# One activation table set, named once per layer, ahead of the attention of the first two layers

## What was changed

One call is put into `mix2_act`, between the fence of the stage and the first copies: it names a set of ScalarE's function tables that holds the exponential and the logarithm. The activations, their order and their waits are the same. In the words of the change the set is loaded once per layer.

```diff
@@ -998,6 +998,7 @@
             act.wait_ge(s["ring_in"], ring_no[use] + 1)
             return ring_bank(use)
 
+        nc.scalar.preload_act_table_set("natural_log_exp_and_others")
         for i, t in enumerate(QK_ORDER):
             nc.scalar.activation(tile(qk_hi, t), tile(heads_t, t), ACT.Copy).then_inc(s["split_hi"], 1)
         nc.scalar.activation(kc_hi[:], kc_t[:], ACT.Copy).then_inc(s["split_hi"], 1)
```

## The computation

```python
def masked_softmax(s, mask):
    s = jnp.where(mask, s.astype(jnp.float32), -jnp.inf)
    m = jnp.max(s, axis=-1, keepdims=True)
    m = jnp.where(jnp.isfinite(m), m, 0.0)
    p = jnp.exp(s - m)
    den = jnp.sum(p, axis=-1, keepdims=True)
    return p / jnp.where(den > 0, den, 1.0)

def stick_breaking_attention(q, k, v):
    """q, k, v: (B, S, H, d). A[t,s] = sigmoid(z_ts) * prod_{s<j<t} (1 - sigmoid(z_tj)), s < t."""
...
    def block(i):
        q0 = i * Q_BLOCK
        qb = lax.dynamic_slice_in_dim(q, q0, Q_BLOCK, axis=1)
        z = jnp.einsum('bthd,bhsd->bhts', qb, kh).astype(jnp.float32) * scale
        t_pos = q0 + jnp.arange(Q_BLOCK)
        past = s_pos[None, :] < t_pos[:, None]
        log_1m = jnp.where(past, jax.nn.log_sigmoid(-z), 0.0)
        tail = lax.cumsum(log_1m, axis=3, reverse=True) - log_1m
        w = jnp.where(past, jnp.exp(jax.nn.log_sigmoid(z) + tail), 0.0)
        return jnp.einsum('bhts,bhsd->bthd', w.astype(v.dtype), vh)
```

## Baseline

| | before |
|---|---|
| time, median of 3 runs | 3876.34 us (3874.94 to 3876.9) |
| the profiled execution: its time, its span | 3864.4 us, 3862.8 us |
| PE busy | 3694.2 us (96%) |
| DVE busy | 1947.5 us (50%) |
| ACT busy | 1520.3 us (39%) |
| granted TensorE clock, mean of the span | 0.954 of full speed |
| first attention stage | from about 566 us to about 775 us of the span |
| second attention stage | from about 2105 us |

### One profiled run, no edit

One profiled execution on the slowest core, in us unless ns is written; L12 is line 12 of the kernel. 1 busy time (PEld: TensorE's weight loads), 2 busy tenths in 40 slices (PEclk: granted clock), 3 DMA queues, 4 the chain that ended last, 5 costly groups with the idle time before them and its releaser, 6 DMA issues.

```text
span 3862.8 us, 48690 instructions
## 1 busy us (share of the span) xinstructions
PE 3694.2 (96%) x17516; PEld 2948.0 (76%) x17516; DVE 1947.5 (50%) x3253; ACT 1520.3 (39%) x2217; POOL 141.2 (4%) x133
## 2 busy tenths in 40 slices
PE   8999978899999999999878999999999998999998
PEld 6888865578888888888755688888887876878886
DVE  4443465745544344433657544544378764434443
ACT  4432245544344234422456443443233334324431
POOL 0000000000100000000000001000000001010001
PEclk9999988899999999999879999999999987989999
DMA  3223330022232322233210122322322210312232
GB/s 130 93 98 109 101 118 1 1 81 89 92 103 93 105 97 95 98 105 108 82 42 1 60 92 83 107 98 98 114 94 83 75 42 28 103 66 87 98 99 70
DMA packets 89166, 322.37 MB, mean 83 GB/s; under 512 B 10640, under 2 KB 10896, under 8 KB 89033
## 3 DMA queue, kind: packets, MB, share of 16 engines
q1 hardware_dynamic: 84384, 304.35, 23.6%
q0 software_dynamic: 3840, 13.17, 1.0%
q10 hardware_dynamic: 808, 3.07, 0.2%
HBM read 318.40 MB, written 10.02 MB: 85 GB/s over the span
## 4 chain that ended last, share of the span: by engine, by line
PE 49%; PEld 32%; issue 10%; DVE 5%; ACT 3%; PEldq 1%; POOLq 0%; DMA 0%; POOL 0%; DVEq 0%; ACTq 0%
PE bank L253 12%; PE bank L255 12%; PE bank L254 12%; PEld bank L255 11%; PEld bank L253 11%; PEld bank L254 10%; PE bank L1378 2%; PE bank L1405 2%; PE bank L847 1%; PE bank L867 1%; PE bank L1394 1%; DVE val L1532 1%; PE bank L838 1%; PE bank L877 1%; PE bank L939 1%
## 5 line engine op out<-in xcount | busy, mean ns | idle before, releaser
L249 DVE TENSOR_TENSOR unit_lo<-unit_raw,unit_hi 128x1024 fp32r<-128x1024 f32 x572 | 700.8, 1227 | 836.5 <-ACT unit_hi L244 827.7
L253 PE MATMUL bank<-h_hi,unit_hi 128*128 128x512 f32 x2688 | 1066.2, 397 | 22.1 <-DVE unit_lo L249 13.1
L255 PE MATMUL bank<-h_hi,unit_lo 128*128 128x512 f32 x2688 | 1057.3, 393 | 0.0
L254 PE MATMUL bank<-h_lo,unit_hi 128*128 128x512 f32 x2688 | 1057.1, 393 | 0.0
L244 ACT ACTIVATE unit_hi<-unit_raw 128x1024 fp32r<-128x1024 f32 x572 | 600.9, 1052 | 394.0 <-PE bank L255 380.4
L253 PEld LDWEIGHTS bank<-h_hi,unit_hi 128*128 128x128 f32 x2688 | 511.6, 190 | 134.8 <-DVE unit_lo L249 14.5
L255 PEld LDWEIGHTS bank<-h_hi,unit_lo 128*128 128x128 f32 x2688 | 511.0, 190 | 108.4
L254 PEld LDWEIGHTS bank<-h_lo,unit_hi 128*128 128x128 f32 x2688 | 511.4, 190 | 106.7 <-issue 1.7
L253 PE MATMUL bank<-act_hi,unit_hi 128*128 128x512 f32 x880 | 346.9, 394 | 0.0
L255 PE MATMUL bank<-act_hi,unit_lo 128*128 128x512 f32 x880 | 345.0, 392 | 0.0
L254 PE MATMUL bank<-act_lo,unit_hi 128*128 128x512 f32 x880 | 341.6, 388 | 0.0
(11 more groups left out here) (276 smaller groups left out, 4360.2 us busy)
## 6 DMA issues: line engine op xcount, KB each, us to landing
unit_raw<-in_units SPq DMA_DIRECT2D x572, 512.0 KB, 3.3
bias_rows<-bias_once POOLq DMA_DIRECT2D x2, 3840.0 KB, 16.6
bias_t<-bias_rows POOLq DMA_DIRECT2D x16, 256.0 KB, 3.2
x<-in_x SPq DMA_DIRECT2D x4, 512.0 KB, 8.0
out_x<-x SPq DMA_DIRECT2D x8, 256.0 KB, 2.0
mixer_gains<-in_mixer_gains ACTq DMA_DIRECT2D x2, 736.0 KB, 5.4
mixer_constants<-in_mixer_constants ACTq DMA_DIRECT2D x2, 560.0 KB, 3.8
bias_t<-bias_rows POOLq DMA_DIRECT2D x8, 128.0 KB, 2.6
```

The lines of the kernel that those rows point to most:

```text
L249: nc.vector.tensor_tensor(w_lo[u % SLOTS][:], raw[u % SLOTS][:], w_hi[u % SLOTS][:].bitcast(F32), ALU.subtract).then_inc(unit_lo, 1)
L253: nc.tensor.matmul(out_ap, w_h, r_h, start=first, stop=False)
L254: nc.tensor.matmul(out_ap, w_h, r_l, start=False, stop=False)
L255: return nc.tensor.matmul(out_ap, w_l, r_h, start=False, stop=last)
```

## Measured

Run time stayed within half a per cent, down by 0.34%.

| | before | after |
|---|---|---|
| median of 8 runs each | 3868.09 us (3862.3 to 3876.9) | 3857.9 us (3848.09 to 3860.57) |
| ratio of the times, 95% interval | | 0.9966 [0.9952, 0.998] |
| the profiled execution: its time, its span | 3864.4 us, 3862.8 us | 3848.09 us, 3846.5 us |
| ACT busy | 1520.3 us | 1498.0 us |
| PE busy | 3694.2 us | 3700.8 us |

By the ratio the kernel became faster by 0.34% (0.2% to 0.48%), which is 13 us of 3868; the two medians alone differ by 10.2 us. The forecast was 22.5 us off 3876.34 us, the median of three runs, which gave 3854 us.

The account below looks back on a forecast made before the run. TensorE was taken to bound the whole span, but ACT's table loads the place of the change. From 3876.34 us, 20.5 us off for loads, 2 us back for DVE and 4 us off for the clock gave 3854 us, range 3841 to 3862 us.

Parts of the forecast that it names:

- first step: Attention stages: with one set for the exponential and Ln, 16 of ACT's 18 table loads go, 20.5 us off.
- second step: The other two loads move from the first exponential to the stage's start, ahead of the copies; counted as even.
- third step: Fourth block's stretch: DVE, busy 26.5 of 30 us, may become the limit; 2 us taken back over both layers.
- fourth step: Eight stalls around Ln, shorter by 2.6 us, may let PE's clock fall less: 4 us off in all.

## Review

### Why the prediction was right in direction and range, and too high in size

The main cause of the measured 13 us is the 16 table loads that the change took away around Ln. Each pair of loads, one ahead of Ln and one ahead of the exponential behind it, stood between PE and the exponential that it waited for. With them gone, the way on ACT from the Abs of a stick-breaking head, by Exp and Ln, to PE's transposes behind the next exponential fell from 7.47 to 4.63 us in the first block and by about 2.84 us in every other block where PE had stood waiting. With one load of each pair put back alone, that way grew by 1.43 us again. An attention stage with a mean granted clock of 0.84 took 238.25 us before and 228.0 us after, and PE's idle time in it fell by those 10.3 us, from 32.8 to 22.5 us; with the eight loads put back it was 27.0 us. In the kernel's time these eight loads cost 7.5 us (+-1.4) at an equal granted clock, though the plain median of those runs lay under the changed kernel's, as they had a higher clock.

That the measured 3857.9 us lies in the range of 3841 to 3862 us is in part luck. The forecast started from 3876.34 us, the median of three runs, and eight runs of the same kernel had a median of 3868.09 us. The measured 0.34% off the first of these would be 3863 us, just outside.

The prediction's first step, that 16 of 18 loads go and that they lie on the path, held, and it put them at 1.283 us each, 20.5 us in all. At the stall a pair was worth 2.84 us and not 2.57, 22.7 us for the eight. For this pair of functions the Trainium skill (ScalarE: Activation LUTs, section "Table sets: the hidden batching unit") says that the set natural_log_exp_and_others serves exp and ln with one load, and this trace agrees: one load per layer is left. That page puts a change of set at about 2.66 us, 1283 ns of load and about 1380 ns of drain (section "What ACT_TABLE_LOAD costs"). Here the load measured 1.283 us too, but the two changes of set around Ln lengthened the way by 2.84 us together, where twice the page's figure would be 5.3 us (an estimate). The measurement decides here.

The second step counted the two loads that stay as even. It missed: the old place, ahead of the first exponential, was free, as the first copy is followed by the first Abs 16.5 us later with or without it; the new place, between the fence and the copies, puts 1.29 us ahead of the copies in each layer, and PE's first scores waited 4.4 us in place of 3.1. With the load moved ahead of the fence ACT had it done while it waited for PE, and the scores' wait was 3.1 us again; the kernel's time (1.3 us less, +-1.7) couldn't tell whether the end moved as well. These 2.6 us put the expected gain near 20 us, an estimate: 8 blocks of 2.84 us less 2.6 us. Two stages at 0.84 give 20.5 us.

The third step gave 2 us to DVE, which was to become the limit in the fourth block. The traces don't show it. Where the clock was the same, the fourth block's way from Abs to the transposes shrank by 2.84 us as well, and the stretch from that Abs to the stage's end by 3.33 us.

The fourth step is the one that failed by most. It said that shorter stalls would let the clock fall less, worth 4 us. In the two stages with a mean clock of 0.84 the time at the granted clock of 0.50, added up from its stretches, did fall, from 77.8 to 71.0 us, but PE's busy time was 205.5 us in both, so its work went no faster for it. Over the runs, the mean granted clock was 0.9506 in 41 before and 0.9503 in 20 after.

And the clock takes a part of the gain away instead, for a reason that the prediction had not seen: where PE is at its lower level (granted clock 0.50), it can be so slow that it is the limit itself, and ACT's loads are hidden behind it. In one run of the kernel before, PE was busy for 12.21 of 12.21 us behind the fourth block's Abs, with both loads in that stretch, while at 0.79 it was busy for 7.51 of 12.20 us. From that Abs to the stage's end, with PE at the lower level and busy throughout the first part of it in both kernels, it took 57.3 us before and 57.2 us after: 0.16 us won, against 3.33 us where the clock was mostly high.

Over all runs, at an equal mean clock, the change is worth 13.8 us (+-1.0), some 6 us under the 20 that the stages give. About 4 of these 6 us can be put down to the measure, by an estimate: with the two stages 10.3 us shorter each, and 6.8 us of that less at the low clock, the mean clock of the whole span would be higher by 0.0015 with everything else the same, and at 2.6 us per 0.001 the comparison at an equal clock counts 4 us of the gain as clock. The other 2 us are less than the 3.2 us that one block loses with its loads hidden. The plain means of the same runs, 3871.6 and 3858.3 us, are 13.3 us apart as well, so the changed kernel's runs had more low clock than this estimate expects of them. Whether that is chance isn't known.

What stays open: only profiled runs show the stages, so how often a block's stall falls into a low stretch isn't known. Nor is it known why the runs with the eight loads put back, and those with the load ahead of the fence, had a higher mean clock (0.9550 and 0.9547) than the changed kernel's (0.9503); if an edit of this kind moves the clock by itself, that is a part of its effect which a comparison at an equal clock leaves out. What sets the place and length of the low-clock stretches in this stage wasn't tried; a run that keeps PE busy through the stalls would be the next one.

### What to carry to other kernels

A table load is worth its duration only where the engine that waits for it would otherwise be ready; look in the trace for stretches in which that engine is itself the limit, at its lower clock above all. When a switch of table set is taken away, the one load that stays is best put where ScalarE waits for something else: behind the fence it held up the copies by 1.29 us here, ahead of it by nothing, though the kernel's time was too noisy to show the difference. And where runs scatter by more than the effect, read each time beside its granted clock: here the kernel with eight loads put back had a median 10.7 us *under* that of the changed kernel, and was 7.5 us slower at an equal clock. The mean clock is not a neutral yardstick, though, as idle time that is taken away at the low clock raises it. The idle time of the waiting engine, in stages of like clock (32.8, 27.0 and 22.5 us here with both loads, one and none), is the cleaner measure.

### What the runs showed of the hardware

The mean granted clock of TensorE went from 0.944 to 0.958 between runs of the same kernel on one core, and by a fitted line each 0.001 was 2.6 us of this kernel's time, up to 32 us between runs of the kernel before. Within one run the same instructions took 246.04 us in the first layer and 238.25 us in the second, with a granted clock of 0.76 and 0.84. PE was busy for 30.72 of 30.72 us in a stretch at 0.50 in which another engine's two table loads of 1.283 us lay hidden, and without the loads the same part of the stage was only 0.16 us shorter. And stages with like clock repeat to 0.3 us or better, between runs and layers, so that a stage can be compared where the whole kernel can't.
